# Score matmuls of the cross-decoder layer: from two heads in alternation to one head after the other

## The diff under test

The loops of the score step are turned around: all twelve matmuls of head 0 come first, then all twelve of head 1, where before each matmul of head 0 was followed by the same one of head 1. The semaphore that VectorE waits for (sc_done) is now raised once behind each head; before, it was raised twice at the end, by the last two matmuls. The matmuls, their operands and their number are the same.

```diff
-                for i in range(4):
-                    for s, (a, b) in enumerate(((0, 0), (0, 1), (1, 0))):
-                        for hp in range(2):
-                            w = score_blocks(g, hp)[i][1]
-                            r = slice(DH * hp, DH * (hp + 1))
-                            c = P * (i + 1) - w
+                for hp in range(2):
+                    r = slice(DH * hp, DH * (hp + 1))
+                    for i, (_, w) in enumerate(score_blocks(g, hp)):
+                        c = P * (i + 1) - w
+                        for s, (a, b) in enumerate(((0, 0), (0, 1), (1, 0))):
                             last = mm(score_bank(g, hp, i, w), qkB[r, 1, a, P * i:P * (i + 1)],
                                       qkB[r, 0, b, c:c + w], start=(s == 0), stop=(s == 2))
-                            if i == 3 and s == 2:
-                                last.then_inc(sc_done, 1)
+                    last.then_inc(sc_done, 1)
```

## The computation

```python
def dilated_window_attention(q, k, v, slopes, window, dilation):
    ...
    sc = jnp.einsum('brnqhd,brnkhd->brnhqk', qb, kb).astype(jnp.float32) * dh ** -0.5
    ...
    bias = -slopes[None, :, None, None] * (delta * dilation).astype(jnp.float32)[:, None]
    sc = jnp.where(valid[:, None], sc + bias, -jnp.inf)
    m = jnp.max(sc, axis=-1, keepdims=True)
    p = jnp.exp(sc - m)
    denom = jnp.sum(p, axis=-1)
    o = jnp.einsum('brnhqk,brnkhd->brnqhd', p.astype(v.dtype), vb).astype(jnp.float32)

def cross_decoder_layer(x, k_sh, v_sh, mem, norm_attn, w_in, w_out, norm_mem, w_mem_kv, norm_ffn, ffn_up, ffn_conv, ffn_down):
    proj = rmsnorm(x, norm_attn) @ w_in
    ...
    for g, (window, dilation) in enumerate(DIL_GROUPS):
        o_g, lse_g = dilated_window_attention(q_dil[:, :, hs], k_sh[:, :, hs], v_sh[:, :, hs], slopes[hs], window, dilation)
    alpha = jax.nn.softmax(jnp.stack(lses, axis=0), axis=0)
    ...
    return x + conv_ffn(rmsnorm(x, norm_ffn), ffn_up, ffn_conv, ffn_down)
```

## Baseline

| what | value |
|---|---|
| time, median of 3 runs | 1379.12 us (1379.09 to 1380.07) |
| the profiled execution: time, span | 1380.07 us, 1378.2 us |
| busy: TensorE, VectorE, ScalarE | 1287.9 us (93%), 814.4 us (59%), 555.3 us (40%) |
| chain that ended last, by engine | PE 83%, DVE 11%, ACT 3% |
| score matmuls of the cross-decoder (line 1487) | 144, the first at 782.5 us, the last at 916.0 us |
| share of these matmuls in the chain from 769 to 925 us | 6.1% |
| all that VectorE's bias (line 1108) waited for score matmuls | 0.8 us, 3 times |

### Its profile

One profiled execution on the slowest core, in us unless ns is written; L12 is line 12 of the kernel. 1 busy time (PEld: TensorE's weight loads), 2 busy tenths in 40 slices (PEclk: granted clock), 3 DMA queues, 4 the chain that ended last, 5 costly groups with the idle time before them and its releaser, 6 DMA issues.

```text
span 1378.2 us, 17557 instructions
## 1 busy us (share of the span) xinstructions
PE 1287.9 (93%) x6167; PEld 1047.5 (76%) x6167; DVE 814.4 (59%) x1294; ACT 555.3 (40%) x922; POOL 102.9 (7%) x132
## 2 busy tenths in 40 slices
PE   5889999998999999999988897877999999999997
PEld 4767777776788888878866676765878888878886
DVE  4856767664677777742247665555477777772222
ACT  5444444434444444431235533433444444442124
POOL 0201222232100000000021000000300000000000
PEclk9999999998999999999999998998999999999997
DMA  6412111102333333323321131211333333322211
GB/s 215 123 31 62 47 47 46 47 16 77 92 91 103 95 91 96 102 92 97 101 80 57 32 92 31 62 46 32 92 92 92 96 102 91 105 93 92 96 72 62
DMA packets 167123, 109.78 MB, mean 80 GB/s; under 512 B 3415, under 2 KB 159391, under 8 KB 167071
## 3 DMA queue, kind: packets, MB, share of 16 engines
q1 hardware_dynamic: 167070, 109.10, 26.1%
HBM read 106.99 MB, written 2.10 MB: 79 GB/s over the span
## 4 chain that ended last, share of the span: by engine, by line
PE 83%; DVE 11%; ACT 3%; issue 2%; DMA 1%; SPq 0%; DVEq 0%; POOL 0%; ACTq 0%; POOLq 0%
PE bank L1431 17%; PE bank L1194 16%; PE bank L1196 16%; PE bank L1195 16%; PE bank L1409 2%; PE bank L1376 2%; PE bank L1343 2%; PE bank L1344 2%; PE bank L1345 2%; DVE w_lo L779 2%; PE bank L1397 1%; PE bank L1532 1%; DVE y_lo L785 1%; PE bank L1378 1%; ACT w_hi L487 1%
## 5 line engine op out<-in xcount | busy, mean ns | idle before, releaser
L1194 PE MATMUL bank<-y_hi,w_hi 128*128 128x512 f32 x928 | 371.1, 400 | 8.4 <-DVE y_lo L785 5.9
L1195 PE MATMUL bank<-y_lo,w_hi 128*128 128x512 f32 x928 | 364.0, 392 | 0.0
L1196 PE MATMUL bank<-y_hi,w_lo 128*128 128x512 f32 x928 | 363.8, 392 | 0.0
L779 DVE TENSOR_TENSOR w_lo<-raw,w_hi 128x1024 fp32r<-128x1024 f32 x196 | 240.7, 1228 | 208.2 <-ACT w_hi L487 207.0
L487 ACT ACTIVATE w_hi<-raw 128x1024 fp32r<-128x1024 f32 x196 | 207.1, 1057 | 370.3 <-PE bank L1431 169.2
L1431 PE MATMUL bank<-ar,w_hi 128*128 (+1 forms) x704 | 217.0, 389 | 1.6 <-DVE af L1003 1.6
L1194 PEld LDWEIGHTS bank<-y_hi,w_hi 128*128 128x128 f32 x928 | 176.1, 190 | 49.1 <-DVE y_lo L785 9.0
L1196 PEld LDWEIGHTS bank<-y_hi,w_lo 128*128 128x128 f32 x928 | 175.8, 189 | 37.6
L1195 PEld LDWEIGHTS bank<-y_lo,w_hi 128*128 128x128 f32 x928 | 176.2, 190 | 36.0 <-issue 1.4
L1431 PEld LDWEIGHTS bank<-ar,w_hi 128*128 128x128 f32 x704 | 132.0, 188 | 29.8 <-DVE af L1003 2.4
L1431 PE MATMUL bank<-ar,w_lo 128*128 (+1 forms) x352 | 137.0, 389 | 0.0
(11 more groups left out here) (173 smaller groups left out, 1485.2 us busy)
## 6 DMA issues: line engine op xcount, KB each, us to landing
raw<-in_a_ffn_up SPq DMA_DIRECT2D x44, 512.0 KB, 3.8
raw<-in_b_ffn_up SPq DMA_DIRECT2D x44, 512.0 KB, 3.8
raw<-in_a_ffn_down SPq DMA_DIRECT2D x22, 512.0 KB, 3.3
raw<-in_b_ffn_down SPq DMA_DIRECT2D x22, 512.0 KB, 3.3
raw<-in_a_w_in SPq DMA_DIRECT2D x20, 512.0 KB, 3.8
raw<-in_w_kv_shared SPq DMA_DIRECT2D x12, 512.0 KB, 3.7
raw<-in_a_w_out SPq DMA_DIRECT2D x8, 512.0 KB, 3.7
raw<-in_b_w_in SPq DMA_DIRECT2D x8, 512.0 KB, 3.6
```

Source lines behind the costliest of these rows:

```text
L779: nc.vector.tensor_tensor(w_lo[:, m % SPLIT, :], raw[:, m % RAW, :], w_hi[:, m % SPLIT, :].bitcast(F32), ALU.subtract).then_inc(lo_done, 1)
L1194: mm(bank, w[0], y[0][:, k, :], start=(k == 0), stop=False)
L1195: mm(bank, w[0], y[1][:, k, :], start=False, stop=False)
L1196: last = mm(bank, w[1], y[0][:, k, :], start=False, stop=(k == KT - 1))
```

## Forecast, written ahead of the run

TensorE was taken to bound the stretch. Pair 0 costs 1.0 us, pair 3 about 0.5, pairs 1, 2 and 4 together 0.3, pair 5 returns 0.1: 1.7 us slower, 1380.8 us, range 1379.2 to 1383.0 us.

## Timing with the edit

New time over old: 1.0073, so slower.

The changed kernel took 1391.2 us at the median (1385.63 to 1392.29, 4 executions) against 1379.28 us of the kernel before (1379.09 to 1380.07): a ratio of 1.0073, 95% interval 1.0044 to 1.0100 (the two medians alone give 1.0086). Timed again it took 1385.26 us (1379.31 to 1394.69, 10 executions) against 1380.51 us: 1.0048, interval 1.0025 to 1.0070 (medians alone 1.0034). It is slower, by about half a per cent, and its executions lie far apart: of 17 in all (three more of the first round took 1385.26, 1387.29 and 1392.86 us) ten took 1379.3 to 1387.3 us and seven 1390.2 to 1394.7 us. All 30 timed executions of the kernel before lie between 1378.0 and 1381.8 us.

The account below looks back on a forecast made before the run.

Parts of the forecast that it names:

- the sign: Whole kernel: predicted 1.7 us slower, 0.12%; chances 0.05 faster, 0.80 within 0.2%, 0.15 slower.
- The steps of 128 columns gain little from the alternation: Score steps with only 128-column blocks: losing the alternation was taken to cost 0.1 us each.
- The steps of pairs 1, 2 and 4: Three score steps of 128 columns on TensorE: predicted to cost 0.3 us together.
- The steps with blocks of 256 columns: Score steps of pairs 0 and 3: 18 matmuls at 0.13 us and 6 at 0.065 us make 2.7 us, 1.0 us more.
- Early release worth next to nothing: VectorE's bias: head 0 released 0.8 us earlier or more, but only 0.06 and 0.10 us of waiting can go.
- Pair 3 passes on half, pair 5 nothing: Pair 3: of 1.0 us, about 0.5 us reaches the end; pair 5: 0.1 us back, as TensorE waits for the softmax.
- a loss over 0.2%: Whole kernel: the slower case, needing the 128-column steps to lose 0.4 us each as well; chance 0.15.

## Afterwards

### Why the prediction missed: the sign was right, one term was a tenth of its size

**Main cause.** There are six score steps, one for each pair of heads (pairs 0 to 5); those of pairs 0 and 3 have mostly blocks of 256 moving columns, the other four only blocks of 128. Before, matmuls of two heads alternated, one on each half of TensorE's rows, and ran side by side. With one head after the other each of the six score steps became about 1 us longer: 2.50 us instead of 1.56 for 24 matmuls of 128 moving columns, 2.70 to 2.78 instead of 1.67 for the two steps with blocks of 256. By the distances between the steps in the traces 4.4 us of that reach the end. With the old order kept, and its steps made as long by 16 more matmuls each, the kernel lost 4.0 us, so it is the length of the steps that costs. The measured loss of the change was 4.75 us at the median in ten executions, and 11.9 us in the first four. What lies above the 4.4 us differs from one execution to the next; in the one long execution that was traced, of a variant with head after head in four of the steps, it is TensorE's clock.

**The step that failed: "The steps of 128 columns gain little from the alternation; I take 0.1 us each."** They lost 0.95 us each without it. The price of 0.065 us for a matmul of 128 columns came from 24 of them in 1.56 us, but those 24 were the alternating ones: it was the price of half a pair that runs side by side. With head after head a matmul needs (2.50 - 0.27) / 23 = 0.097 us from start to start in the mean of a step, 0.27 us being the length of the last one. The steps of pairs 1, 2 and 4 were to cost 0.3 us together; they cost 0.96 + 0.99 + 0.96 = 2.9 us. That is nearly all of the difference between the 1.7 us predicted and the 4.4 us that the steps cost.

**What sets the pace.** The 0.097 us is a mean. In the trace of the changed kernel neighbouring matmuls of one head start 0.106 to 0.115 us apart; only where head 1 takes over from head 0 do some eight of them run side by side, most of them 0.05 to 0.06 us apart. In the old order two matmuls, one of each head, started within 0.007 us of each other, and the next two mostly 0.106 to 0.112 us later. So each half of the rows kept its pace of 0.11 us, and the alternation let both halves work at once. With half of the weight columns loaded, and everything else in a step of 128 columns the same, the 24 matmuls took 1.47 instead of 2.50 us, (1.47 - 0.22) / 23 = 0.054 us each, and most neighbours started 0.054 to 0.063 us apart. With the loops exchanged so that no two neighbours add into the same columns the step stayed at 2.51 us. So with 128 moving columns a lone head's pace goes with the weight columns, and not with the sums. Whether it is their load or the write of as many rows of results, and whether at 64 weight columns the 128 moving columns take over as the limit, is not shown. The Trainium skill ("TensorE: Matmul & The Clock Gate", section "LDWEIGHTS (loading the stationary operand)") puts a weight load at its columns divided by 1.2, in ns, whatever the rows: an estimate by that page is 107 ns for 128 columns and 53 ns for 64. The paces of 106 to 115 and 54 to 63 ns agree with it or lie a little above; the load records of the trace are longer, 0.188 and 0.132 us, and differ by 0.056 us. The Trainium skill ("TensorEngine Tiling (Array Packing)", section "Key Properties") says that different tiles can run weight loads and matmuls in parallel; the alternating step, 24 in 1.56 us, agrees.

**The steps with blocks of 256 columns: right in sum, in part by luck.** 1.0 us more was predicted for each, mainly from a row of a lone head, 12 memory-score matmuls of 256 columns on one half of the rows; 1.1 and 1.0 us were measured. But two prices were off and made up for each other: the 18 matmuls of 256 columns were priced at 0.13 us and mostly start 0.117 to 0.121 us apart, and the 6 of 128 columns at the same 0.065 us that failed above.

**Early release worth next to nothing: right, but head 0 came no earlier.** The prediction had head 0 released 0.8 us earlier or more, and VectorE then still on the low part of the values. In the traces VectorE's bias for pair 1 begins 1.58 us after the start of the step, against 1.59 us before: the first head of the slower order is through when both heads of the old one were. Its waiting for scores went from 0.8 to 0.7 us in all. With the new order and the release put back to the end of the step VectorE waited 8.4 us for scores, and the kernel still took 1386.1 us: early release keeps VectorE from waiting longer, but no cost of that waiting shows beyond the scatter.

**Pair 3 passes on half, pair 5 nothing: right in size.** Of the 1.03 us by which the step of pair 3 grew, 0.42 us reached the value products behind it (0.5 predicted). At pair 5 the gather of the softmax coefficients came 6.89 us after the start of the step in both kernels; 0.1 us back had been predicted.

**What the prediction left out: the clock.** With head after head only in the four steps of 128 columns the kernel took 1391.25 us at the median, although those steps should cost 2.9 us. In its traced execution, of 1390.9 us, the granted clock fell inside two of these steps, from 2.4 to 1.2 GHz, and the projections behind began at 0.43 us a matmul instead of 0.23. Against the first trace of the changed kernel this cost 3.15 and 3.07 us, and without it the execution would have taken 1384.7 us, by that sum. Ahead of the first of the two falls TensorE had waited 1.16 us, done four small matmuls and worked through part of the score step; but in both traces of the changed kernel the same wait (1.16 and 1.17 us) and the same four matmuls stand ahead of that step, and the clock stayed up (1.00 from 800 to 810 us).

Of 17 executions of the changed kernel ten took 1379 to 1387 us and seven 1390 to 1395 us, the medians of the two groups 7.2 us apart. That its long ones lose their time in the same way is likely but not shown, as none of them was traced. What makes the clock fall in one execution and not in another stays open. A fall inside a score step does not need the new order: in the trace of the kernel before it fell inside the step of pair 2, which took 1.78 us where the others of its kind took 1.55 or 1.56 us. Here are that step and two stretches (busy us and instructions of PE, PEld, DVE, ACT, POOL; then the granted clock, DMA share, GB/s):

```profile
822.35 1.78 PE L1487 MATMUL bank<-ar 64*128 64x128 f32 x24
...
820.00:825.00 5.00, 3.84 (x33) 3.02 (x32) 3.76 (x8) 1.66 (x2) 0.00 (x0) 0.85 0.32 90
825.00:830.00 5.00, 5.00 (x19) 3.97 (x18) 2.42 (x17) 3.31 (x16) 0.00 (x0) 0.81 0.21 63
```

Nor did the new order bring the long executions each time: with both heads released at the end of the step, and with the loops inside a head exchanged, nine executions took 1383.0 to 1387.7 us. The old order padded to the same length reached 1388.5 us at most in five.

The range of 1379.2 to 1383.0 us would not have held the time even without the clock: 1379.1 + 4.4 is 1383.5 us. The chance of 0.15 for a loss over 0.2% was given to this case, in which the steps of 128 columns lose 0.4 us or more each as well, and was too small for a term that rested on no row of a lone head.

### What to carry to other kernels

Small matmuls on half of the rows are cheap only as long as their neighbour in program order sits on the other half; a loop order that groups them by half makes each wait for the one before it on that half (0.097 us a matmul here in the mean, against (1.56 - 0.27) / 23 = 0.056 us in alternation). A price read from a row holds for the neighbours that the row had: before using it for a new order, look for a row with the new neighbours, or bound it by one. And an earlier release is worth only what the released engine waits at that point, here 0.8 us in six steps.

### What the runs showed of the hardware

Two matmuls on different halves of the rows started within 0.007 us of each other, and the next two mostly followed 0.106 to 0.112 us later; neighbours on the same half started 0.106 to 0.115 us apart (128 weight and 128 moving columns, float32r). A lone head's matmul costs little more with 256 moving columns than with 128 (18 of 256 and 6 of 128 in 2.70 us, 24 of 128 in 2.50 us), and with 64 weight columns instead of 128 it takes about half the time at 128 moving columns (24 in 1.47 us). And the clock can cost an execution more than the change itself: in the long one that was traced it took 6.2 us, by the distances, where the four longer steps account for 2.9 us. Executions of the changed kernel lay 15 us apart (1379.3 to 1394.7 us), while the kernel before kept within 4 us.
